# First layer's mixture of experts and the attention behind it in one block, with V made tile by tile between the sums per token

## The diff under test

The first layer's expert loop, the sums per token, the scale and shift, and the attention stand in one block, `one_block(experts, merge, attention)`; the second layer's expert loop and its sums stand in another. Semaphores are now cleared after the two `modulate` blocks ahead of the expert layers. GpSimd counts up `all_scattered` behind its loop, and the loads of the pairs wait for that. The new stage `merge` replaces `combine` and `modulate`: the two parts of V's weights are loaded once the last expert's product is done; the pairs go through eight buffers; after each tile's sum, and between the additions of the next one, X of the tile is updated and normed, turned on TensorE, scaled and shifted on ScalarE on its way to hT, and its V is made. The weights of Q and K are loaded into pair buffers as these come free. The loop's own buffers are views of the attention's. In the second layer the load of G stands ahead of the pairs.

The diff, indentation ignored and cut:

```diff
+def one_block(nc, *stages):
+    with nc.Block() as block:
+        @block.sync
+        def _(sp):
+            for stage in stages:
+                if stage.sync:
+                    stage.sync(sp)
+        @block.tensor
+        def _(pe):
+            for stage in stages:
+                if stage.tensor:
+                    stage.tensor(pe)
...
+def recycle(nc, m, keep=()):
+    nc.clear_and_free_semaphores([x for x in m.used if x not in keep])
+    m.used[:] = [x for x in m.used if x in keep]
+    nc.all_engine_barrier()
...
-def attention_weights(m, io):
-    m.wc = m.W[:].rearrange("p a b -> p (a b)").rearrange("p (c k n) -> p c k n", c=6, k=KC)
-    return lambda sp: [attention_load(sp, m, io, c) for c in (0, 2)], None
+def value_weights(m):
+    return m.W[:].rearrange("p a b -> p (a b)")[:, 0:2 * KC * 512].rearrange("p (n k c) -> p n k c", n=2, k=KC)
+def row_pairs(m):
+    return m.W[:].rearrange("p a b -> p (a b)")[:, 2 * KC * 512:].rearrange("p (b k d) -> p b k d", b=8, k=2)
+def score_weights(m, c):
+    at = {0: 4, 2: 6, 1: 0, 3: 2}[c]
+    return row_pairs(m)[:, at:at + 2].rearrange("p b k d -> p (b k d)").rearrange("p (k n) -> p k n", k=KC)
...
 def attention_load(sp, m, io, c):
-    sp.dma_start(m.wc[:, c], io["da_w_qkv"][0].rearrange("(p k) n -> p k n", p=P)[:, :, c * 512:c * 512 + 512]).then_inc(m.qkv_in[c], 16)
+    dst = score_weights(m, c) if c < 4 else value_weights(m)[:, c - 4]
+    sp.dma_start(dst, io["da_w_qkv"][0].rearrange("(k p) n -> p k n", p=P)[:, :, c * 512:c * 512 + 512]).then_inc(m.qkv_in[c], 16)
...
-def attention(nc, m, io):
+def attention(ctx, nc, m, io):
+    qT, kT, v, o, pdT, tmp = a.qT, a.kT, a.v, a.o, a.pdT, a.tmp
...
+    def sync(sp):
+        for c, pairs in ((0, 6), (2, 8), (1, 10), (3, 12)):
+            sp.wait_ge(a.pair_used, pairs)
+            attention_load(sp, m, io, c)
         sp.dma_start(cosT[:], io["k_cos"]).then_inc(consts_in, 16)
-                for c in (1, 3, 4, 5):
-                    attention_load(sp, m, io, c)
-                sp.wait_ge(raw_done, UNITS)
+        sp.wait_ge(a.v_done, 2 * TT)
         for n in range(2):
-                    sp.dma_start(wc[:, n], io["da_w_out"][0].rearrange("(k p) n -> p k n", p=P)[:, :, n * 512:n * 512 + 512]).then_inc(w_out_in, 16)
+            sp.dma_start(value_weights(m)[:, n], io["da_w_out"][0].rearrange("(k p) n -> p k n", p=P)[:, :, n * 512:n * 512 + 512]).then_inc(w_out_in, 16)
+        sp.wait_ge(raw_done, UNITS)
         norm_rows_load(sp, m, 1, 1, 1, m.rows_in)
...
-                for i in range(2 * TT):
-                    t, n = i // 2, i % 2
-                    pe.wait_ge(w_in[4 + n], 16)
-                    if i >= 2:
-                        pe.wait_ge(v_out, i - 1)
-                    for k in range(KC):
-                        mm = pe.matmul(m.ps[:, 4 + i % 2, :], m.hT[:, k, t * P:(t + 1) * P], wc[:, 4 + n, k, :], start=(k == 0), stop=(k == KC - 1))
-                    mm.then_inc(v_done, 1)
-                    if i == 0:
                 rotate(UNITS - 1)
...
-                for i in range(2 * TT):
-                    act.wait_ge(v_done, i + 1)
-                    act.activation(v[:, i // 2, (i % 2) * 512:(i % 2) * 512 + 512], m.ps[:, 4 + i % 2, :], ACT.Copy).then_inc(v_out, 1)
...
-def moe(nc, m, io, layer, nt):
...
+    r.all_scattered = m.sem(f"{L}_all_scattered")
...
+def moe_then_attention(nc, m, io):
+    with ExitStack() as ctx:
+        def sb(name, shape, dt=F32):
+            return ctx.enter_context(nc.sbuf_tensor(f"att_{name}", shape, dt))
+        a = m.att = Memory()
+        r = moe_memory(nc, ctx, m, 0, TT)
+        a.kT = sb("kT", [P, HEADS, 2 * SEQ])
+        a.v = sb("v", [P, TT, D])
+        r.shared = a.kT[:].rearrange("p h n -> p (h n)")
+        r.xg = a.v
         route(nc, m, io, r)
-        experts(nc, m, io, r)
-        if layer == 0:
+        a.qT = sb("qT", [P, HEADS, SEQ])
+        a.o = sb("o", [P, 2, D])
+        a.p = sb("p", [P, 2, 2, 512])
+        a.pdT = sb("pdT", [P, 2, 512])
+        a.tmp = sb("tmp", [P, D])
+        m.qkv_in = [m.sem(f"att_w_in{c}") for c in range(6)]
+        a.pair_used, a.v_done, a.v_out = (m.sem(f"att_{n}") for n in ("pair_used", "v_done", "v_out"))
+        r.xT = a.qT[:].rearrange("p h n -> p (h n)").rearrange("p (b k n) -> p b k n", b=2, k=KC)
+        r.y = a.o
+        r.sl, r.hf = a.tmp[:].rearrange("p (i b n) -> p i b n", i=2, b=2)[:, 0], a.tmp[:].rearrange("p (i b n) -> p i b n", i=2, b=2)[:, 1]
+        r.hfT = a.pdT[:].rearrange("p a b -> p (a b)")[:, 0:4 * P].rearrange("p (b n) -> p b n", b=2)
+        one_block(nc, experts(ctx, nc, m, io, r), merge(ctx, nc, m, io, r), attention(ctx, nc, m, io))
-            nc.clear_and_free_semaphores(m.used)
-            m.used.clear()
-            nc.all_engine_barrier()
-        combine(nc, m, io, r)
+def moe_then_out(nc, m, io):
+    with ExitStack() as ctx:
+        def sb(name, shape, dt=F32):
+            return ctx.enter_context(nc.sbuf_tensor(f"moe1_{name}", shape, dt))
+        r = moe_memory(nc, ctx, m, 1, 2)
+        r.shared = m.hT[:].rearrange("p a b -> p (a b)")
+        r.xg = sb("xg", [P, UNROLL, D])
+        route(nc, m, io, r)
+        r.xT = sb("xT", [P, 2, KC, P])
+        r.sl, r.hf, r.hfT = (sb(n, [P, 2, 2 * P]) for n in ("sl", "hf", "hfT"))
+        r.y = sb("y", [P, 2, D])
+        one_block(nc, experts(ctx, nc, m, io, r), combine(ctx, nc, m, io, r))
...
             pool.sem_inc(pass_done, 1)
+        pool.sem_inc(r.all_scattered, 1)
+    return Programs(sync, tensor, vector, scalar, gpsimd)
+def merge(ctx, nc, m, io, r):
+    def sb(name, shape, dt=F32):
+        return ctx.enter_context(nc.sbuf_tensor(f"mrg_{name}", shape, dt))
+    a = m.att
+    pairs = row_pairs(m)
+    G = a.p[:].rearrange("p a b n -> p (a b n)").rearrange("p (s d) -> p s d", s=2)
+    junk = a.pdT[:].rearrange("p a b -> p (a b)")
+    xjunk = a.tmp
+    xs = a.o
+    mrow = sb("mrow", [4 * KC, P])
+    mod = sb("mod", [P, 2, 2, KC])
+    q = m.sem
+    gate_in, mod_in, mod_turned, mod_done = q("mrg_gate_in"), q("mrg_mod_in"), q("mrg_mod_turned"), q("mrg_mod_done")
+    pair_in = [q(f"mrg_pair_in{b}") for b in range(8)]
+    NP = TOPK // 2
+    PAIRS = TT * NP
+    def sync(sp):
+        npass = sp.value_load(r.passes[0:1, 0:1], min_val=1, max_val=4)
+        sp.wait_ge(r.y_done, npass * NE)
+        for c in (4, 5):
+            attention_load(sp, m, io, c)
+        for s in range(2):
+            sp.dma_start(mrow[16 * s:16 * s + 16, :], m.MOD[1, s, 0:2, :].rearrange("i (k p) -> (i k) p", p=P)).then_inc(mod_in, 16)
+        sp.wait_ge(r.all_scattered, 1)
+        for n in range(PAIRS):
+            if n == NP:
+                for s in range(2):
+                    sp.dma_start(G[:, s, :], m.MOD[0, s, 5, :].partition_broadcast(P)).then_inc(gate_in, 16)
+            if n >= 8:
+                sp.wait_ge(a.pair_used, n - 7)
+            t, k = n // NP, 2 * (n % NP)
+            sp.dma_start(pairs[:, n % 8], m.Y6.rearrange("(k t) d -> t k d", k=TOPK)[t * P:(t + 1) * P, k:k + 2]).then_inc(pair_in[n % 8], 16)
+    def vector(dve):
+        steps = [0]
+        def add_pair(t, n):
+            acc = r.shared[:, t * D:(t + 1) * D]
+            at = t * NP + n
+            dve.wait_ge(pair_in[at % 8], 16 * (at // 8 + 1))
+            dve.scalar_tensor_tensor(acc, pairs[:, at % 8, 0, :], r.gk[:, t, 2 * n:2 * n + 1], acc, ALU.mult, ALU.add).then_inc(added, 1)
+            steps[0] += 1
+            dve.wait_ge(added, steps[0])
+            dve.scalar_tensor_tensor(acc, pairs[:, at % 8, 1, :], r.gk[:, t, 2 * n + 1:2 * n + 2], acc, ALU.mult, ALU.add).then_inc(a.pair_used, 1)
+            dve.wait_ge(a.pair_used, at + 1)
+        def add_x(t):
+            acc = r.shared[:, t * D:(t + 1) * D]
+            if t == 0:
+                dve.wait_ge(gate_in, 32)
+            dve.wait_ge(y_std, t + 1)
+            dve.reciprocal(yrstd[:, t:t + 1], ystd[:, t:t + 1]).then_inc(y_rec, 1)
+            dve.wait_ge(y_rec, t + 1)
+            dve.scalar_tensor_tensor(acc, acc, yrstd[:, t:t + 1], G[:, t // 2, :], ALU.mult, ALU.mult).then_inc(scaled, 1)
+            dve.wait_ge(scaled, t + 1)
+            dve.tensor_tensor(m.X[:, t, :], m.X[:, t, :], acc, ALU.add).then_inc(x_done, 1)
+        def scale_x(t):
+            dve.wait_ge(x_std, t + 1)
+            dve.reciprocal(xrstd[:, t:t + 1], xstd[:, t:t + 1]).then_inc(x_rec, 1)
+            dve.wait_ge(x_rec, t + 1)
+            if t >= 2:
+                dve.wait_ge(turned, t - 1)
+            dve.tensor_scalar(xs[:, t % 2, :], m.X[:, t, :], xrstd[:, t:t + 1], None, ALU.mult).then_inc(xs_done, 1)
+        for t in range(TT):
+            for n in range(NP):
+                add_pair(t, n)
+                if n == NP - 1:
+                    dve.sem_inc(summed, 1)
+                elif t:
+                    (add_x, scale_x)[n](t - 1)
+        add_x(TT - 1)
+        scale_x(TT - 1)
+    def scalar(act):
+        def value_copy(t, n):
```

(288 more changed lines are left out.)

899 lines of the change are left out of this document (372 added, 527 removed).

## What the kernel has to compute

```python
# layer 0, after its mixer: 512 tokens (latent and context)
y = moe_ffn(tok, ...)          # sum over top 6 experts, times the gates, plus the shared expert
x   = x   + m_lat[5] * rms_norm(y[:256], norm_g[0, 3])
ctx = ctx + m_ctx[5] * rms_norm(y[256:], norm_g[0, 3])
# layer 1
hx = rms_norm(x,   norm_g[1, 0]) * (1 + m_lat[1]) + m_lat[0]
hc = rms_norm(ctx, norm_g[1, 0]) * (1 + m_ctx[1]) + m_ctx[0]
qx = apply_rope(hx @ w_q);  kx = apply_rope(hx @ w_k);  kc = hc @ w_k
v_all = concatenate([hc @ w_v, hx @ w_v])     # 512 x 1024
s = q @ k_all.T * scale;  p = softmax(s)      # 8 heads, 2 parts each
o = (p[0] - lam * p[1]) @ v_all
x = x + m_lat[2] * rms_norm(rms_norm(o) * ... @ w_out, norm_g[1, 1])
# then the second mixture of experts, on the 256 latent tokens
```

## Baseline

| what | value |
| --- | --- |
| median of three executions | 1998.99 us |
| the profiled execution | 2001.97 us, span 2000.2 us |
| TensorE, VectorE, ScalarE busy | 1488.5, 900.2, 418.6 us |
| 1024 to 1042 us | TensorE 0, VectorE 7.08 us busy, DMA share 0.67, 237 GB/s |
| 1042 to 1075 us | TensorE 0, VectorE 28.84 us busy, DMA share 0.87, 347 GB/s |
| 1075 to 1094 us | TensorE 5.91, VectorE 16.92 us busy, granted clock 0.50 |
| 1105 to 1196 us | TensorE 90.86 of 91 us busy, granted clock 1.00 |
| 1196 to 1249 us | TensorE 52.31 of 53 us busy, granted clock 1.00 |
| scatters of 960 to 1330 us, issue to landing | 5.7 us, median |
| first scores of the attention on TensorE | from 1247.04 us |

### Its profile

One profiled execution on the slowest core, in us unless ns is written; L12 is line 12 of the kernel. 1 busy time (PEld: TensorE's weight loads), 2 busy tenths in 40 slices (PEclk: granted clock), 3 DMA queues, 4 the chain that ended last, 5 costly groups with the idle time before them and its releaser, 6 DMA issues. The chain is left out here.

```text
span 2000.2 us, 27311 instructions
## 1 busy us (share of the span) xinstructions
PE 1488.5 (74%) x7058; PEld 713.3 (36%) x7059; DVE 900.2 (45%) x1848; ACT 418.6 (21%) x839; POOL 362.6 (18%) x598
## 2 busy tenths in 40 slices
PE   5887896768898776787811999875877777777770
PEld 1222433333344333333301654533433333333330
DVE  1597014355564433545328120823644444444434
ACT  3012212112111221212212001721222222122221
POOL 0100010422222222222100000003322222222210
PEclk7898997879999988888965999987988988899895
DMA  9734655469999999999646511006999999999954
GB/s 349 301 126 167 215 188 197 175 234 374 381 384 371 393 379 382 350 367 389 265 163 253 182 62 44 1 27 264 376 390 398 406 389 380 371 390 390 367 226 161
DMA packets 124133, 561.56 MB, mean 281 GB/s; under 512 B 19601, under 2 KB 20897, under 8 KB 84655
## 3 DMA queue, kind: packets, MB, share of 16 engines
q1 hardware_dynamic: 103030, 519.57, 68.1%
q0 software_dynamic: 19200, 37.90, 5.8%
q10 hardware_dynamic: 1848, 3.43, 0.5%
HBM read 545.52 MB, written 32.10 MB: 289 GB/s over the span
## 5 line engine op out<-in xcount | busy, mean ns | idle before, releaser
L1394 PE MATMUL ps<-W,moe1e_xT 128*64 128x256 f32 x1984 | 276.8, 427 | 132.2 <-issue 110.7
L1394 PE MATMUL ps<-W,moe0e_xT 128*64 128x256 f32 x1632 | 227.9, 428 | 106.4 <-issue 97.3
L1474 DVE STREAM_TRANSPOSE moe0e_xT<-moe_xg 32x256 f32<-32x256 f32 x616 | 268.1, 435 | 83.3 <-issue 75.6
L1474 DVE STREAM_TRANSPOSE moe1e_xT<-moe_xg 32x256 f32<-32x256 f32 x528 | 229.7, 435 | 74.5 <-issue 50.1
L1394 PEld LDWEIGHTS ps<-W,moe1e_xT 128*64 128x64 f32 x1984 | 149.8, 152 | 261.5 <-issue 217.4
L1394 PEld LDWEIGHTS ps<-W,moe0e_xT 128*64 128x64 f32 x1632 | 123.8, 153 | 212.3 <-issue 176.9
L1492 DVE TENSOR_TENSOR moe0e_hf<-moe0e_sl,ps 128x256 f32<-128x256 f32 x64 | 26.9, 421 | 240.5 <-ACT moe0e_sl L1515 240.3
L1492 DVE TENSOR_TENSOR moe1e_hf<-moe1e_sl,ps 128x256 f32<-128x256 f32 x64 | 26.9, 421 | 230.7 <-ACT moe1e_sl L1515 230.6
L1397 PE MATMUL ps<-W,moe0e_xT 128*128 128x512 f32 x208 | 105.7, 656 | 24.9 <-issue 16.7
L1442 PE MATMUL ps<-W,moe1e_hfT 128*64 128x512 f32 x496 | 119.0, 601 | 3.0 <-issue 3.0
L555 PE MATMUL ps<-hT,W 128*128 128x512 f32 x192 | 96.9, 652 | 5.0 <-PEq L162 5.0
(11 more groups left out here) (312 smaller groups left out, 1633.2 us busy)
## 6 DMA issues: line engine op xcount, KB each, us to landing
W<-in_moe_w_gate SPq DMA_DIRECT2D x128, 1024.0 KB, 14.8
W<-in_moe_w_up SPq DMA_DIRECT2D x128, 1024.0 KB, 25.5
W<-in_moe_w_down SPq DMA_DIRECT2D x128, 1024.0 KB, 21.5
W<-in_ada_w SPq DMA_DIRECT2D x48, 1024.0 KB, 6.8
W<-y_scratch SPq DMA_DIRECT2D x18, 1024.0 KB, 14.5
W<-in_da_w_qkv SPq DMA_DIRECT2D x6, 2048.0 KB, 14.6
W<-in_cf_w_in SPq DMA_DIRECT2D x3, 2048.0 KB, 24.7
W<-in_cf_w_out SPq DMA_DIRECT2D x1, 4096.0 KB, 12.8
```

Source lines behind the costliest of these rows:

```text
L1394: mm = pe.matmul(up_bank(s)[j * SMALL:(j + 1) * SMALL, :, 0:P], xT[:, s % 2, k, 0:SMALL], up_weights(s, k)[:, :, j * P:(j + 1) * P], start ...
L1474: last = dve.transpose(xT[p * BLK:(p + 1) * BLK, s % 2, :, t * BLK:(t + 1) * BLK], xg[t * BLK:(t + 1) * BLK, s, :].rearrange("t (k p) -> t ...
```

## Measured

Run time went down by 2.7%.

The changed kernel takes 1942.67 us, the median of four executions from 1939.68 to 1943.82 us; the kernel before took 1996.76 us over its four executions, 1994.4 to 2000.06 us. The ratio is 0.9726, with a 95% interval of 0.9705 to 0.9746: 54.1 us less. The forecast was 1958 us within 1944 to 1974 us, so the time came out faster than the range allowed.

The account below looks back on a forecast made before the run. TensorE was to set the pace while V is made: 38 us gained up to the first layer's scores, about 6 us at the second layer's end, less 2 to 4 us for clearings, makes 41 us: 1958 us, range 1944 to 1974 us.

Parts of the forecast that it names:

- That V moves into TensorE's idle stretch and TensorE then sets the pace: First layer, between last scatter and scores: V starts near 1052 us, four tiles end near 1116 us, TensorE slower than VectorE.
- 31 us for this stretch behind the loads: First layer, first load to scores: V made before Q and K, which then run as before; V no longer hides a rotation.
- 7 us from loads that wait for the scatters alone, in the first layer, and about 6 us at the end of the second: Loads went out 15.6 and 14.1 us after the last scatter's issue; scatters land after 5.7 us, so waiting can shrink.
- 2 to 4 us for the clearings of semaphores: Two clearings of semaphores in place of one were to take back 2 to 4 us of the gain.
- The way to a slower kernel, expert loops that slow down by 0.4 us per expert: Merged expert loops, other buffers and code: 0.4 us more for each of 128 experts, 51 us, 2010 us; chance of slower 0.03.

## Afterwards

### Why the forecast had the larger part right and the size too small

The changed kernel is 54.1 us faster, 1942.67 against 1996.76 us (ratio 0.9726). Two causes make up nearly all of it. V, made in the stretch in which TensorE had waited for the sums, is worth 32.7 us: with V put back behind Q and K alone, the kernel took 1976.12 us, against 1943.43 us for the changed one. A drain of GpSimd that no longer stands in front of the loads is worth 21 us: with the ends of the two blocks put back alone it took 1964.16 us. With both put back it took 1997.16 us beside 1997.12 us for the kernel before, so the rest of the change gives nothing beyond the 2.6 us that this comparison can tell apart.

- **That V moves into TensorE's idle stretch and TensorE then sets the pace: right.** The forecast let V start 30 us behind the first load and take 64 us with the turning and the slow start; the trace has 30.5 and 60.3 us, with TensorE busy for 60.27 of 60.30 us. The granted clock was 0.50, the lower level of 1.2 GHz, in the idle stretch before V and 0.96 over V. V's products took 58.3 us instead of 55.3: 3 us for the slow start, forecast as 4.
- **31 us for this stretch behind the loads: near.** The time from first load to first scores fell from 217.8 to 182.9 us, by 34.9 us; the 4 us above the forecast are V's stretch, which was 60.3 and not 64 us. V's place gives 32 of them: with V behind Q and K it is 214.8 us. Not all of V's 55 us is gained, since its stretch begins 30.5 us behind the load and Q and K could have begun at 66.8 us: 36.3 us of V's stretch fall into idle time and 24 us still delay Q and K, in place of the 56.2 us that V took between Q and K and the scores before. What is left, 32 us, is V's gain.
- **7 us from loads that wait for the scatters alone, in the first layer, and about 6 us at the end of the second: this step failed.** The trace has 12.1 us in the first layer (15.6 to 3.5 us) and, in the second, 10.7 us (14.1 to 3.4 us) and 1.7 us more behind the loads, where the load of G, the row that scales the normed sum, now stands ahead of the pairs (that this load gives the 1.7 us was not tried alone). The forecast took 5.7 us for the landing of the last scatter, the median over scatters that ran beside the experts' weight loads. The last one runs alone and landed in 3.3 us in the first layer and 3.1 us in the second. Behind the landing the forecast still left about 3 us in front of the loads, and the changed kernel has 0.3 us. And it named nothing that filled the rest of the gap; it was for the most part one instruction, GpSimd's drain at the end of a block in which it had issued 128 indirect DMAs, 10.51 us in both layers. With that drain alone put in front of the loads of the merged kernel, and no end of a block, the kernel took 1965.09 us, 21.7 us more. By the traces this term gave 24.5 us and not 13, so it alone is 11.5 us short.
- **2 to 4 us for the clearings of semaphores: about right.** The records show 1.6 and 1.5 us for the two new ones. The old one had cost 1.4 us, and its end is counted in the 12.1 us of the first layer.
- **The way to a slower kernel, expert loops that slow down by 0.4 us per expert: did not come.** From first gather to last scatter the first layer took 609.5 us before and 607.4 and 611.9 us in two traces after, the second 560.1 before and 559.8 and 560.5 us after. (51 us on top of 1958 us would have been 2009 us, not 2010.)

By the traces the terms are 12.1 + 34.9 + 12.4 - 3.1 = 56.3 us, against 7 + 31 + 6 - 3 = 41 us in the forecast; the medians say 54.1 us, and 56.9 us in the set in which the kernel was measured again. The two traced executions lie further apart, 62.3 us; 2.4 us of the rest are the experts' loops of the two layers, which vary by as much between executions of one kernel.

During the experiments a step of mine failed too. I took the scale and shift between the sums for 9 us of the gain in this stretch. By the traces it is 2 us: with V back behind Q and K the first projection began 66.8 us behind the first load, 68.8 us before. VectorE's work fell by 8 us there (53.45 to 45.43 us busy), but it waited 8.1 us for ScalarE's square sums and roots, against 1.8 us before: ScalarE now also writes hT of each tile between them, in eight pieces of 2.90 us together where one of 1.02 us had stood. The way from VectorE's last instruction to Q grew by 1.6 us for the same reason. The fused stage pays because it hands V its first tile early, not because it is shorter.

The Trainium skill says in "DMA: Bandwidth & Descriptors", section "Two DMAs through the same engine are not ordered", that the ordering an author has is a DMA's completion semaphore: once its full increment has arrived, the data has landed. The loads of the changed kernel rest on that alone, and the trace agrees that nothing more was needed for their start: the scatter was issued at 1011.39 us, its wait was over by 1014.7 us, and the load went out at 1014.91 us.

### What to carry to other kernels

Where a stage on GpSimd issues indirect DMAs and another engine goes on with their results, let that engine wait for a count that GpSimd gives after the DMAs' own semaphores, and let the block's end come later: the drain, 10.5 us here after 128 DMAs, then runs beside the next stage. For moving work into an idle stretch, price it by where the stretch starts and what it pushes back: here V began 36 us earlier than Q and K could, and that, less the 4 us that its stretch grew by, was the gain, and not its 55 us. And look at the sequencer's records in a gap before sharing it out among causes, with the landing time of the very transfer at its edge rather than the median.

### What the runs showed that I had not expected

GpSimd's drain behind a loop with indirect DMAs took 10.51 or 10.52 us in all fourteen places where it was met in seven traces, in both layers and wherever it stood, though the last scatter had landed before it began. It is not a fixed time. In each of the seven traces five drains of GpSimd follow DMAs that it had issued since its last drain, and their length goes with the number of these:

| DMAs issued by GpSimd since its last drain | drain |
| --- | --- |
| 12, indirect (ahead of the second layer's experts) | 1.05 us |
| 20, direct (the mixer) | 1.69 us |
| 24, indirect (ahead of the first layer's experts) | 2.01 to 2.02 us |
| 128, indirect (a layer's experts, both layers) | 10.51 to 10.52 us |

That is 0.082 to 0.087 us for each DMA, direct or indirect, and the same in all seven traces; GpSimd's drains with no DMA since the last one took 0.03 to 0.26 us. No run changed the number alone, so that it is the number that sets the length is read from these rows and not shown by an experiment.
